# A WKV phase whose inverse's level matrix is transposed by VectorE in 32x32 blocks

## What was changed

X, the transpose of Z, was made by four 128x128 TensorE transposes into PSUM and a ScalarE copy to SBUF, for each of the five levels. Now `turn_z` makes it on VectorE, by four instructions that each handle 64 partitions x 256 elements and transpose every 32x32 block in place; X has two buffers. The order of VectorE's work changes (the state update moves from before `keep_q(i, 2)` to after `keep_q(i, 3)`; `kh` and `decay` of the next chunk move from before `keep_q(i, 4)` to the end), and TensorE's fillers and transposes are placed anew. The transposes of v, k and b stay on TensorE and ScalarE.

```diff
-        X = ph.sb("X", [P, W])
+        X = [ph.sb(f"X{v}", [P, W]) for v in range(2)]
...
-                def keep_x(i, n):
-                    act.wait_ge(x_psum, NL * i + n + 1)
-                    nc.scalar.copy(X[:, :], bX[:, :]).then_inc(x_kept, 1)
...
+                def turn_z(i, n):
+                    if n:
+                        dve.wait_ge(z_kept, NL * i + n)
+                    else:
+                        dve.wait_ge(init, i + 1)
+                        if i:
+                            dve.wait_ge(z_psum, NL * i - 1)
+                    for d in range(2):
+                        for p in range(2):
+                            m = nc.vector.transpose(X[(NL * i + n) % 2][64 * p:64 * p + 64, :].rearrange("p (j m c) -> p j m c", j=RJ, m=2)[:, :, d, :],
+                                                    Z[i % 2][64 * d:64 * d + 64, :].rearrange("p (j m c) -> p j m c", j=RJ, m=2)[:, :, p, :])
+                    m.then_inc(x_kept, 1)
...
                     keep_q(i, 0)
                     keep_pair(i)
+                    turn_z(i, 1)
                     keep_q(i, 1)
                     if more:
                         dve.wait_ge(exps, i + 2)
                         inverse_decayed(i + 1, bh, B_)
+                    turn_z(i, 2)
+                    keep_q(i, 2)
+                    if more:
+                        if b:
+                            dve.wait_ge(p_psum, i)
+                        decayed_a(i + 1)
+                    turn_z(i, 3)
+                    keep_q(i, 3)
                     if b:
                         dve.wait_ge(s_psum, i)
...
-                    keep_q(i, 2)
-                    if more:
-                        if b:
-                            dve.wait_ge(p_psum, i)
-                        decayed_a(i + 1)
-                    keep_q(i, 3)
                     if more:
                         if b:
                             dve.wait_ge(y1_done, i)
                         decayed_r(i + 1)
-                        inverse_decayed(i + 1, kh, KD_)
-                        decay(i + 1)
+                    turn_z(i, 4)
                     keep_q(i, 4)
                     if more:
                         start_inverse(i + 1)
                         keep_rb(i + 1)
+                        turn_z(i + 1, 0)
+                        inverse_decayed(i + 1, kh, KD_)
+                        decay(i + 1)
...
                         run(qz, HEADS, a_l[:, n, :], Z[v], TIMES).then_inc(q_psum, 1)
-                        if i or n:
-                            pe.wait_ge(x_kept, N + n)
...
-                        transpose(bX, Z[v]).then_inc(x_psum, 1)
...
                     run(bF, TIMES, kh[v], ar[v], HEADS).then_inc(pair_gram, 1)
+                    gate(i + 2, 0)
                     z_level(0)
-                    gate(i + 2, 0)
...
                     transpose(bT, vin[v]).then_inc(transposed, 1)
+                    gate(i + 2, 2)
                     z_level(1)
-                    gate(i + 2, 2)
...
                     z_level(2)
-                    gate(i + 2, 4)
...
                     q_level(3)
+                    gate(i + 2, 4)
+                    pe.wait_ge(t_kept, NT_ * i + 1)
+                    transpose(bT, kh[v]).then_inc(transposed, 1)
                     gate(i + 2, 5)
-                    pe.wait_ge(x_kept, N + 4)
-                    transpose(bT, kh[v]).then_inc(transposed, 1)
                     z_level(3)
...
                     q_level(4)
                     gate(i + 2, 6)
-
-                    q_level(4)
-                    gate(i + 2, 7)
                     if more:
...
                         gram_t(i + 1)
+                    gate(i + 2, 7)
                     z_level(4)
```

More of the change, by code:

```diff
@@ L1033, in wkv_phase @@
         bF = ph.ps("bF", [P, 2, RJ, 2, C])
-        bX, bZ = [ph.ps(f"b{n}", [P, W]) for n in "XZ"]
-        bT = bX
+        bT, bZ = [ph.ps(f"b{n}", [P, W]) for n in "TZ"]
         gate_w, gate_in = shared.w, shared.w_in
@@ L1042, in wkv_phase @@
         bf = bF[:, :, 0:RJ // 2, :, :].rearrange("p h n x c -> p h (n x c)")
-        names = ("exps operands a_gram t_gram pair_gram transposed a_kept a_masked z_masked init q_psum q_kept z_psum z_kept x_psum x_kept g_v rb_v t_kept "
+        names = ("exps operands a_gram t_gram pair_gram transposed a_kept a_masked z_masked init q_psum q_kept z_psum z_kept x_kept g_v rb_v t_kept "
                  "p2_done p_psum p_kept u_psum u_kept y1_done y_psum y_kept y_out s_psum s_first s_kept gate_psum gate_kept gate_out").split()
-        (exps, operands, a_gram, t_gram, pair_gram, transposed, a_kept, a_masked, z_masked, init, q_psum, q_kept, z_psum, z_kept, x_psum, x_kept, g_v, rb_v, t_kept,
+        (exps, operands, a_gram, t_gram, pair_gram, transposed, a_kept, a_masked, z_masked, init, q_psum, q_kept, z_psum, z_kept, x_kept, g_v, rb_v, t_kept,
          p2_done, p_psum, p_kept, u_psum, u_kept, y1_done, y_psum, y_kept, y_out, s_psum, s_first, s_kept, gate_psum, gate_kept, gate_out) = [ph.sem(n) for n in names]
@@ L1174, in _ @@
                         nc.scalar.copy(grid(pp[:, :]), banks(bp)).then_inc(p_kept, 1)
-                    if a:
-                        keep_x(i, 0)
                     if more:
@@ L1184, in _ @@
                     if a:
-                        keep_x(i, 1)
                         keep_t(i, 1, vt)
                         keep_z(i, 1)
-                        keep_x(i, 2)
                         keep_z(i, 2)
@@ L1195, in _ @@
                     if a:
-                        keep_x(i, 3)
                         keep_t(i, 2, kt)
                         keep_z(i, 3)
+                        keep_t(i, 3, bt)
                     if more:
@@ L1201, in _ @@
                     if a:
-                        keep_t(i, 3, bt)
-                        keep_x(i, 4)
                         keep_z(i, 4)
@@ L1259, in _ @@
                 start_inverse(0)
+                turn_z(0, 0)
                 keep_rb(0)
@@ L1388, in q_level @@
                         run(qz, HEADS, a_l[:, n, :], Z[v], TIMES).then_inc(q_psum, 1)
-                        if i or n:
-                            pe.wait_ge(x_kept, N + n)
-                        before = NT_ * i + (0, 0, 1, 1, 3)[n]
-                        if before:
-                            pe.wait_ge(t_kept, before)
-                        transpose(bX, Z[v]).then_inc(x_psum, 1)
                     def z_level(n):
@@ L1398, in z_level @@
                         pe.wait_ge(x_kept, N + n + 1)
-                        run(qz, TIMES, X, Q, HEADS).then_inc(z_psum, 1)
+                        run(qz, TIMES, X[(N + n) % 2], Q, HEADS).then_inc(z_psum, 1)
                     if b:
@@ L1409, in _ @@
                     run(bF, TIMES, kh[v], ar[v], HEADS).then_inc(pair_gram, 1)
+                    gate(i + 2, 0)
                     z_level(0)
-                    gate(i + 2, 0)
                     if b:
                         pe.wait_ge(p_kept, i)
-                        pe.wait_ge(z_kept, N)
                         solve(o)
+                    else:
+                        gate(i + 2, 1)
                     q_level(1)
-                    gate(i + 2, 1)
+                    if b:
+                        gate(i + 2, 1)
                     pe.wait_ge(v_in[v], (i // 2 + 1) * V_IN)
-                    pe.wait_ge(x_kept, N + 2)
+                    if i:
+                        pe.wait_ge(t_kept, NT_ * i)
                     transpose(bT, vin[v]).then_inc(transposed, 1)
+                    gate(i + 2, 2)
                     z_level(1)
-                    gate(i + 2, 2)
                     if b:
@@ L1441, in _ @@
                     q_level(3)
+                    gate(i + 2, 4)
+                    pe.wait_ge(t_kept, NT_ * i + 1)
+                    transpose(bT, kh[v]).then_inc(transposed, 1)
                     gate(i + 2, 5)
-                    pe.wait_ge(x_kept, N + 4)
-                    transpose(bT, kh[v]).then_inc(transposed, 1)
                     z_level(3)
+                    pe.wait_ge(t_kept, NT_ * i + 2)
+                    transpose(bT, bh[v]).then_inc(transposed, 1)
                     if more:
@@ L1450, in _ @@
                         gram_a(i + 1)
-                    pe.wait_ge(t_kept, NT_ * i + 2)
-                    transpose(bT, bh[v]).then_inc(transposed, 1)
+                    q_level(4)
                     gate(i + 2, 6)
-                    q_level(4)
-                    gate(i + 2, 7)
                     if more:
```

## The computation

```python
def wkv7_scan(r, w, k, v, a_vec, b_vec):
    def step(state, inp):
        r_t, w_t, k_t, v_t, a_t, b_t = inp
        sa = jnp.einsum('bhvk,bhk->bhv', state, a_t)
        state = (state * w_t[:, :, None, :] + sa[..., None] * b_t[:, :, None, :]
                 + v_t[..., None] * k_t[:, :, None, :])
        return state, jnp.einsum('bhvk,bhk->bhv', state, r_t)
    ...
    _, y = lax.scan(step, s0, xs)
```

## Where the time went without the edit

| | before |
|---|---|
| median of 3 runs | 4397.13 us (4396.46 to 4398.4) |
| profiled execution: span | 4396.9 us |
| wkv levels, first to last | about 683 to 1098 us of the span |
| PE busy over the span | 4222.6 us (96%) |
| DVE busy over the span | 1547.7 us (35%) |
| ACT busy over the span | 1087.2 us (25%) |

### Its profile

One profiled execution on the slowest core, in us unless ns is written; L12 is line 12 of the kernel. 1 busy time (PEld: TensorE's weight loads), 2 busy tenths in 40 slices (PEclk: granted clock), 3 DMA queues, 4 the chain that ended last, 5 costly groups with the idle time before them and its releaser, 6 DMA issues. The chain is left out here.

```text
span 4396.9 us, 65132 instructions
## 1 busy us (share of the span) xinstructions
PE 4222.6 (96%) x25176; PEld 2345.8 (53%) x25177; DVE 1547.7 (35%) x2837; ACT 1087.2 (25%) x1863; POOL 277.4 (6%) x326
## 2 busy tenths in 40 slices
PE   9999999998999899989997999999999997999998
PEld 6555446777445688854554444444444454444443
DVE  4564564443432322233856110101556444111013
ACT  1364223444210011111653000000356331000002
POOL 0000002222000011010000000000000000000000
PEclk9999999999999899999998999999999998999999
DMA  2301155332422499950124788888411245888886
GB/s 87 155 24 32 38 212 140 90 92 63 136 101 77 168 382 366 350 210 20 39 79 176 254 320 308 324 307 319 154 34 38 73 172 187 320 308 323 308 320 244
DMA packets 411748, 807.84 MB, mean 184 GB/s; under 512 B 140945, under 2 KB 276113, under 8 KB 378641
## 3 DMA queue, kind: packets, MB, share of 16 engines
q1 hardware_dynamic: 382496, 704.01, 45.9%
q0 software_dynamic: 16848, 61.35, 4.7%
q10 hardware_dynamic: 12192, 39.46, 2.2%
HBM read 682.77 MB, written 121.63 MB: 183 GB/s over the span
## 5 line engine op out<-in xcount | busy, mean ns | idle before, releaser
L3181 PE MATMUL ec0e_pg<-ec_wg,ec0e_xT 128*128 128x512 f32 x1024 | 442.1, 593 | 1.6 <-ACT ec0e_xT L3261 1.6
L3181 PE MATMUL ec1e_pg<-ec_wg,ec1e_xT 128*128 128x512 f32 x1024 | 442.2, 593 | 1.6 <-ACT ec1e_xT L3261 1.6
L3181 PEld LDWEIGHTS ec0e_pg<-ec_wg,ec0e_xT 128*128 128x128 f32 x1024 | 194.8, 190 | 245.9 <-issue 245.9
L3181 PEld LDWEIGHTS ec1e_pg<-ec_wg,ec1e_xT 128*128 128x128 f32 x1024 | 194.8, 190 | 245.9 <-issue 245.9
L3209 PE MATMUL ec1e_py<-late_wd,ec1e_hidT 128*128 128x512 f32 x512 | 226.2, 595 | 3.6 <-ACT ec1e_hidT L3237 3.6
L3209 PE MATMUL ec0e_py<-late_wd,ec0e_hidT 128*128 128x512 f32 x512 | 226.2, 595 | 3.6 <-ACT ec0e_hidT L3237 3.6
L3538 PE MATMUL lrui_pA<-lrui_xT,lrui_w 128*128 128x512 f32 x512 | 221.3, 593 | 1.4 <-DVE lrui_xT L3691 1.4
L785 PE MATMUL front_pz<-h_h_all,h_w 128*128 128x512 f32 x480 | 209.5, 594 | 3.2 <-PEq L91 3.2
L3232 ACT ACTIVATE ec0e_sg<-ec0e_pg 128x512 f32<-128x512 f32 x32 | 19.1, 597 | 591.7 <-PE ec0e_pg L3181 591.7
L3232 ACT ACTIVATE ec1e_sg<-ec1e_pg 128x512 f32<-128x512 f32 x32 | 19.1, 598 | 591.2 <-PE ec1e_pg L3181 591.2
L3538 PEld LDWEIGHTS lrui_pA<-lrui_xT,lrui_w 128*128 128x128 f32 x512 | 97.4, 190 | 124.0 <-issue 124.0
(11 more groups left out here) (692 smaller groups left out, 6521.5 us busy)
## 6 DMA issues: line engine op xcount, KB each, us to landing
ec_wg<-in_moe_w_gate_up_dram SPq DMA_DIRECT2D x256, 1024.0 KB, 6.5
late_wd<-in_moe_w_down_dram SPq DMA_DIRECT2D x256, 512.0 KB, 4.5
moe_wb<-in_w_dram SPq DMA_DIRECT2D x32, 1024.0 KB, 12.1
h_h_all<-in_w_dram SPq DMA_DIRECT2D x32, 1024.0 KB, 13.1
yb<-mlaa_zero SPq DMA_DIRECT2D x1, 16384.0 KB, 43.1
moe_w2b<-in_w_dram SPq DMA_DIRECT2D x16, 1024.0 KB, 12.7
mixed_mixT<-in_w_dram SPq DMA_DIRECT2D x16, 1024.0 KB, 11.9
yb<-ahead_rows ACTq DMA_DIRECT2D x32, 512.0 KB, 7.3
```

What stands on the lines that cost most here:

```text
L3181: return nc.tensor.matmul(pg[:, b, :], xT[:, k, :], wg[:, k, b * HALF:(b + 1) * HALF], start=k == 0, stop=k == KD - 1)
```

## Forecast, written ahead of the run

TensorE was taken to bound the wkv phase: 2.5 us saved less 1.0 to 1.5 waited, about 1.1 a chunk, gives 15 us over 14 filled chunks; less some 3 in the last two, 12 us faster, 4385 us, range 4366 to 4404.

## On the chip

The edit hardly moved the run time (+0.14%).

The changed kernel takes 4404.39 us against 4398.82 us for the kernel before (medians of 20 runs each): ratio 1.0014, 95% interval 1.0007 to 1.002. It is slower by about 6 us.

The account below looks back on a forecast made before the run.

Parts of the forecast that it names:

- the price of this wait: Pair Gram product early in the next chunk: TensorE waits 1 us, perhaps 1.5 if GpSimd's concurrent work slows VectorE.
- TensorE bounds the phase, and five transposes fewer save 2.5 us a chunk: Wkv phase: TensorE busy 25.85 of 26.00 us in a filled chunk; five transposes leave it, 0.5 us each.
- One place is not covered: the pair Gram product waits for kh and decay: Next chunk's kh and decay follow rb and level 0's turn, ending about 5.5 us; TensorE finishes the Q product at 4.6.
- A turn was put at 1.35 us: VectorE's four transpose instructions on 256 elements: about 1.35 us, estimated from operations on 252 elements starting 0.33 us apart.
- the time up to rb: VectorE early in the chunk: rb starts 2.73 us after the t Gram product starts and lasts about 0.6 us.
- The wait costs its own length and nothing more: Pair Gram product in filled chunks: only the wait's 1.0 to 1.5 us is subtracted from the 2.5 us saved.
- 14 filled chunks gain 15 us: Filled chunks of the wkv phase: net gain about 1.1 us each, 15 us over 14 of them.
- The last two chunks, without fillers, give back 3 us: End of the wkv phase: with no fillers to cover a turn, the last two chunks lose some 3 us.
- The rival that was named for the slower side: Turns at 0.7 us an instruction, 2.6 us each; five levels' waits nearly 5 us a chunk; about 4430 us; slower: 0.20.

## Review

### Why the prediction was wrong

The forecast was 12 us faster; the kernel came out about 6 us slower. The main cause: two operations of VectorE that a TensorE product early in the chunk (the pair Gram product, of kh and ar) waits for, kh and decay of the next chunk, were moved behind the start of the inverse, the masking of rb and the turn of level 0 (a turn is the four transposes that make X from Z). TensorE, which bounds the phase, waits for them about 1.76 us in each chunk but the first, 26.6 us in all. With these two operations alone put back to their old place the kernel took 4372.83 us, 27 us below the kernel before and 32 us below the changed one, and the wait was gone. The wait, 26.6 us, and a lower clock after it, about 7 us, add up to about 34 us, close to those 32. So the step that failed is the price of this wait: it was put at 1.0 to 1.5 us a chunk, with nothing for the clock.

- *TensorE bounds the phase, and five transposes fewer save 2.5 us a chunk.* Right as TensorE's work. In the shortest chunk of each kernel TensorE was busy 25.64 of 25.79 us before and 23.37 of 25.28 us after, 2.3 us less; with kh and decay put back it was busy 39.2 us less over the phase, 2.45 us in each of 16 chunks. As time a little less came: a filled chunk then took 24.46 us in the mean, against 26.59 us before, 2.13 us less.
- *One place is not covered: the pair Gram product waits for kh and decay.* Right in kind, and this wait is what the outcome turns on. The size failed: 1.0 to 1.5 us was forecast, 1.76 us came. Two terms were too small. A turn was put at 1.35 us from the spacing of plain operations on 252 elements, 0.33 us; the four transposes start 0.45 us apart, and a turn takes 1.80 us. And the time up to rb was kept from the kernel before, where the start of the inverse (Z) took 0.90 us:

```profile
861.70 0.90 DVE L1235 TENSOR_TENSOR wkv_Z<-wkv_z,linear_tab 128x512 f32<-128x512 f32 x1
```

It took 1.65 us in the changed kernel. Both times GpSimd was at its masks, which had begun 4.60 us earlier before and 2.62 us earlier after; that this moment makes the difference is argued. That GpSimd's work is what lengthens it is shown: with most of GpSimd's masking left out it took 0.7 us and the kernel 4386.8 us. The two terms add 1.2 us; TensorE came to the wait some 0.4 us later than forecast, which hid part of it.

- *The wait costs its own length and nothing more.* Here a term was left out: after five of the 15 waits the granted clock fell to the lower level for part of the next microseconds. With the waits filled by spare matmuls, and nothing else changed, the clock stayed at 1.00 and the kernel took 4399.48 us, as long as the kernel before; that puts this part at about 7 us, as much as the measured loss.
- *14 filled chunks gain 15 us.* Over 13 of them, from one start of the inverse to another, the kernel lost 2.6 us (345.63 to 348.27 us). A chunk took 26.59 us in the mean before. After, the nine chunks without a fall of the clock took 26.24 us, a gain of 0.35 us and not 1.1; that is about 2.13 less 1.76 us. The four with one took 28.04 us, 7.2 us more in all: the falls of the clock took more than the chunks gave.
- *The last two chunks, without fillers, give back 3 us.* Wrong: from the same point to the phase's end they took 59.1 us before and 57.6 us after. The first chunk, counted in the sum like the other filled ones, lost 4.6 us (29.83 to 34.39 us): there the turn stands ahead of rb, TensorE waits 1.9 us for rb, no products of an earlier chunk fill the time between levels, and the clock falls below 1.00 from 685 to 695 us and from 700 to 705 us. What each of these cost was not tested.

The parts add up: 4.6 us in the first chunk, 2.6 us in the filled ones and 1.5 us back at the end make 5.7 us, as the phase shows.

The rival that was named for the slower side, a transpose of 0.7 us an instruction and waits at all levels, is not what happened: a transpose takes 0.44 us, and the turns of the other levels are almost covered (7.5 us of waits for the copy of Q in all, 6.7 us of them in the last two chunks, which have no fillers).

### What to carry to other kernels

When work moves from the engine that bounds a stage to one that has time, the order on the second engine decides: list what the first engine needs next, and keep those operations where the second engine still has time to spare, ahead of the new work and of what leads up to it. Here two operations of under 1 us in the wrong place cost 32 us, more than the 27 us that the change gains with them in the old place. Moving them only ahead of the turn, still behind the start of the inverse and rb, gained nothing that could be told (4404.25 us): they grew longer beside GpSimd's work, and what the turn then delayed was waited for instead. Read durations from a row of the same kind of instruction beside the same neighbours, and count an idle stretch of TensorE with the slower clock that may follow it.

### What the runs showed of the hardware

- A VectorE operation on 128 x 512 elements that reads two SBUF tiles took 0.69 us alone and 0.9 to 1.66 us while GpSimd multiplied SBUF tiles; a copy of four columns took 1.22 instead of 0.16 us. Operations with one operand in PSUM (rb, 0.68 us) and the transposes, with one in SBUF (0.44 us), were not longer. The Trainium skill, "SBUF — State Buffer", section "Who interferes with whom", says that a VectorE instruction with two SBUF inputs contends with a GpSimd instruction that reads SBUF, and that a copy can too. The rows here agree, 0.69 against 1.65 us for two inputs and 0.16 against 1.22 us for the copy.
- A float32 transpose of 64 partitions x 256 elements takes 0.44 us, and the next one starts 0.45 us after it; a plain operation on 252 elements starts 0.33 us after another.
- In the profiled run of the changed kernel the granted clock fell after five of 15 idle stretches of TensorE, all of 1.75 to 1.93 us, and not after the other ten. In the one profiled run with kh and decay ahead of the turn it fell after none of the stretches of 1.48 us between 710 and 1080 us. What sets apart the stretches after which it fell wasn't tested.
